# Narrow weight blocks as three rounded products beside the wide chunks, and new lists for the heads' steps

## The diff under test

The order of blocks becomes one wide block with two narrow ones throughout, and the order of pieces becomes one wide chunk, then two narrow chunks. Narrow chunks are split into high and low parts like wide ones, through four buffers instead of two, prepared three pieces ahead; each slice takes three rounded products with the window's own two parts. `own` and its scaling are gone; VectorE reads the narrow results out of the accumulators with the scale in the same pass, instead of ScalarE. The index units run beside the convolution blocks, four a piece over twelve wide chunks; the top-k steps are spread over chosen pieces, and the gates come in the last wide chunks. ORDER and FIRST_ORDER become written lists with the same names of steps, and `weave` and `in_turn` are gone.

```diff
-    order = [("keys", 0, C_KI), ("kv", 0, C_K)]
-    order += [("index", j, C_QI + j * P) for j in range(8)]
-    order += [("kv", j, C_K + j * P) for j in range(1, 4)]
+    order = [("keys", 0, C_KI)]
+    for j in range(2 * KV):
+        order += [("kv", j, C_K + j * P), ("index", 2 * j, C_QI + 2 * j * P), ("index", 2 * j + 1, C_QI + (2 * j + 1) * P)]
...
-        own = sbt("own", [P, KT, OWNX])
-        RAW = 6
-        wH = [sbt(f"wH{i}", [P, CK, P], F32R) for i in range(2)]
-        wL = [sbt(f"wL{i}", [P, CK, P], F32R) for i in range(2)]
+        RAW, PARTS, AHEAD = 6, 4, 3
+        wH = [sbt(f"wH{i}", [P, CK, P], F32R) for i in range(PARTS)]
+        wL = [sbt(f"wL{i}", [P, CK, P], F32R) for i in range(PARTS)]
...
-        narrow_bank, rel_bank = bank[3:5], bank[5:8]
+        square_bank, narrow_bank, rel_bank = bank[5:8], (bank[5], bank[7]), (bank[3], bank[4], bank[6])
...
-        pieces = []
-        for s, (kind, j, _) in enumerate(BLOCKS):
-            pieces += [("wide", s, c) for c in range(NCH)] if s in WIDE else [("narrow", s, 0)]
+        pieces = [("wide", 0, c) for c in range(NCH)]
+        for s in WIDE[1:]:
+            beside = [("narrow", n, c) for n in (s + 1, s + 2) for c in range(NCH)]
+            for c in range(NCH):
+                pieces += [("wide", s, c)] + beside[2 * c:2 * c + 2]
+        assert len(pieces) == NCH * len(BLOCKS)
+        piece_of = {(s, c): i for i, (_, s, c) in enumerate(pieces)}
+        steps_after = np.cumsum([3 if kind == "wide" and c == NCH - 1 else 1 for kind, _, c in pieces]).tolist()
...
+        UNITS_AT, UNIT_PIECES = 4, 12
...
+        index_from = FIRST_CONV * NCH
+        selects_from = piece_of[WIDE[FIRST_CONV + UNIT_PIECES // NCH], 0]
+        select_pieces = [i for i in range(selects_from, len(pieces)) if (i - selects_from) % 12 in ((2, 3, 4, 5, 7) if pieces[i][1] < WIDE[FIRST_CONV + H] else (2, 3, 4, 5, 7, 8))][:SELECTIONS]
+        gates_from = (FIRST_CONV + 13) * NCH
...
-                        old, oc = divmod(n - RAW, NCH)
-                        if old in WIDE:
-                            sp.wait_ge(low_ready, wide_of(old) * NCH + oc + 1)
-                        else:
-                            sp.wait_ge(narrow_steps, narrow_of(old) * NCH + oc + 1)
+                        sp.wait_ge(low_ready, n - RAW + 1)
...
-                for k in range(KT):
-                    pool.wait_ge(window_low, k + 1)
-                    pool.tensor_tensor(own[:, k, :], hH[:, k, TOK - OWNX:].bitcast(F32), hL[:, k, TOK - OWNX:].bitcast(F32), ALU.add).then_inc(own_whole, 1)
-                    if k in FIRST_CHUNKS:
-                        low_part(FIRST_CHUNKS.index(k))
...
+                def low_part(n):
+
+                    pool.wait_ge(high_ready, n + 1)
+                    pool.tensor_tensor(wL[n % PARTS][:, :, :], raw[slot(n)][:, :, :], wH[n % PARTS][:, :, :].bitcast(F32), ALU.subtract).then_inc(low_ready, 1)
...
+                def high_part(n):
                     act.wait_ge(raw_loaded[slot(n)], 16 * (n // RAW + 1))
-                    if m >= 2:
-
-                        act.wait_ge(wide_steps, steps_when_used(m - 2))
-                    nc.scalar.activation(wH[m % 2][:, :, :], raw[slot(n)][:, :, :], ACT.Copy).then_inc(high_ready, 1)
+                    if n >= PARTS:
+
+                        act.wait_ge(piece_steps, steps_after[n - PARTS])
+                    nc.scalar.activation(wH[n % PARTS][:, :, :], raw[slot(n)][:, :, :], ACT.Copy).then_inc(high_ready, 1)
...
-                def narrow_block(s):
-                    kind = BLOCKS[s][0]
-                    o = narrow_of(s)
-                    back, width = (0, OWNX) if kind == "own_conv" else (BACK, OWN)
-                    if o < 2:
-                        pe.wait_ge(evacuated, 4 + o)
-                    else:
-                        pe.wait_ge(narrow_out, o - 1)
-                    for c in range(NCH):
-                        n = s * NCH + c
-                        if o == 0:
-                            pe.wait_ge(own_ready, c + 1)
-                        pe.wait_ge(raw_loaded[slot(n)], 16 * (n // RAW + 1))
-                        for k in range(CK):
-                            kk = c * CK + k
-                            last = pe.matmul(narrow_bank[o % 2][:, 0:width], raw[slot(n)][:, k, :], own[:, kk, back:], start=kk == 0, stop=kk == KT - 1)
-                        last.then_inc(narrow_steps, 1)
+                        last.then_inc(piece_steps, 1)
+
+                def narrow_chunk(s, c):
+
+                    o, n = narrow_of(s), piece_of[s, c]
+                    low, high = wL[n % PARTS], wH[n % PARTS]
+                    a = TOK - (OWNX if BLOCKS[s][0] == "own_conv" else OWN)
+                    into = narrow_bank[o % 2][:, 0:TOK - a]
+                    if c == 0:
+                        if o < 2:
+                            pe.wait_ge(meaned, 1)
+                        else:
+                            pe.wait_ge(narrow_out, o - 1)
+                    pe.wait_ge(low_ready, n + 1)
+                    for k in range(CK):
+                        kk = c * CK + k
+                        pe.matmul(into, low[:, k, :], hH[:, kk, a:], start=kk == 0, stop=False)
+                        pe.matmul(into, high[:, k, :], hL[:, kk, a:], start=False, stop=False)
+                        last = pe.matmul(into, high[:, k, :], hH[:, kk, a:], start=False, stop=kk == KT - 1)
+                    last.then_inc(piece_steps, 1)
...
-                def own_conv(j):
-                    n = stored_number(NARROW[8 + 2 * j])
-                    dve.wait_ge(narrow_out, 8 + 2 * j + 1)
+                def narrow_evacuate(s):
+                    kind, j, _ = BLOCKS[s]
+                    o, n = narrow_of(s), stored_number(s)
+                    of = narrow_bank[o % 2]
+                    dve.wait_ge(piece_steps, steps_after[piece_of[s, NCH - 1]])
+                    if kind == "index":
+                        V.tensor_tensor(qi[:, j, :], of[:, 0:OWN], inv_rms[:, OWN_FROM:], ALU.mult).then_inc(narrow_out, 1)
+                        return
                     if n >= 2:
                         dve.wait_ge(own_stored[n % 2], 16 * (n // 2))
+                    if kind != "own_conv":
+                        V.tensor_tensor(oy[n % 2][:, 0:OWN], of[:, 0:OWN], inv_rms[:, OWN_FROM:], ALU.mult).then_inc(narrow_out, 1)
+                        return
+                    V.tensor_tensor(obuf[:, 0:HIST + P], of[:, BACK - HIST:BACK + P], inv_rms[:, OWN_FROM - HIST:SEQ], ALU.mult)
+                    V.tensor_copy(obuf[:, HIST + P:2 * HIST + P], cw[:, j, 0:HIST])
+                    V.tensor_tensor(obuf[:, 2 * HIST + P:], of[:, BACK + P:OWNX], inv_rms[:, SEQ:], ALU.mult).then_inc(narrow_out, 1)
+                    dve.wait_ge(narrow_out, o + 1)
+                    V.tensor_copy(own_tails[:, j, 0, :], obuf[:, P:P + HIST])
+                    V.tensor_copy(own_tails[:, j, 1, :], obuf[:, OWN_IN - HIST:])
                     convolve(oy[n % 2][:, :], obuf, j, OWN_OUT, oconvolved)
...
-ORDER = weave(
-    (0.078, 0.554, D_STEPS), (0.072, 0.892, E_STEPS), (0.634, 0.993, F_STEPS), (0.144, 0.613, N_STEPS), (0.000, 0.760, A_STEPS), (0.601, 0.981, U_STEPS), (0.080, 0.366, P_STEPS), (0.610, 0.610, [("D_mask", 2), ("D_mask", 3)]), (0.036, 0.150, steps("D_keys", 2)), (0.052, 0.802, O_STEPS))
-
-FIRST_ORDER = weave((0.0, 0.1, [("R_rows", 0)]), (0.0, 0.4, N_STEPS), (0.3, 0.6, V_STEPS), (0.4, 1.0, A_STEPS))
...
+ORDER = [
+    ("D_keys", 0), ("D_keys", 1), ("A_logits", 0), ("D_gram", 0), ("E_read", 0), ("D_decay", 0), ("A_bias", 0), ("O_part", 0), ("D_gram", 1),
+    ("E_state", 0), ("D_product", 0), ("P_square", 0), ("A_logits", 1), ("D_decay", 1), ("A_bias", 1), ("E_read", 1), ("U_queries", 0), ("D_gram", 2),
...
+FIRST_ORDER = [
+    ("N_turn", 0), ("V_turn", 0), ("N_turn", 1), ("N_turn", 2), ("V_turn", 1), ("N_turn", 3), ("V_turn", 2), ("N_turn", 4), ("N_squares", 0),
+    ("V_turn", 3), ("N_norms", 0), ("A_logits", 0), ("A_bias", 0), ("A_logits", 1), ("A_bias", 1), ("A_max", 0), ("A_exp", 0), ("R_rows", 0),
+    ("N_gates", 0), ("A_turn_p", 0), ("A_turn_p", 1), ("V_turn", 4), ("A_values", 0), ("A_scale", 0), ("A_turn_o", 0),
+]
```

More of the change, by code:

```diff
@@ L227, in project_window, with wide_number @@
             units += [("sample", hd, 0) for hd in (2 * m, 2 * m + 1)]
-        UNITS_AT = 6
-        index_from = [i for i, p in enumerate(pieces) if p[0] == "wide" and p[1] == WIDE[2]][0]
-        EACH = 1
+        UNITS_AT, UNIT_PIECES = 4, 12
         SELECTIONS = -(-SAMPLE_TOP // 8) + -(-PROMPT_TOP // 8) + 3
-        gates_from = index_from + 28 + -(-SELECTIONS // EACH)
+        def wide_number(i):
+            kind, s, c = pieces[i]
+            return WIDE.index(s) * NCH + c if kind == "wide" else -1
+        index_from = FIRST_CONV * NCH
+        selects_from = piece_of[WIDE[FIRST_CONV + UNIT_PIECES // NCH], 0]
```

(97 more changed lines are left out.)

106 lines of the change are left out of this document (44 added, 62 removed).

## What the kernel has to compute

```python
def _layer(x, conv_state, delta_state, past_k, past_v, past_ki,
           norm_w, w_in, conv_w, a_log, dt_bias, gnorm_w, w_out):
    ...
    h = _rmsnorm(x, norm_w)
    q_a, k_a, v_a, z_a, q_i, k_i, w_i, qkv_b, z_b, a_b, b_b = _split_proj(h @ w_in)
    ...
    o_a = _dsa_attention(q_a.reshape(B, T, KV_HEADS_A, GROUP_A, HEAD_DIM_A),
                         q_i.reshape(B, T, IDX_HEADS, IDX_DIM), w_i * IDX_SCALE,
                         k_all, v_all, ki_all, P)
    o_a = o_a * jax.nn.silu(z_a)
    conv_out, new_conv = _causal_conv(qkv_b, conv_state, conv_w)
    ...
    o_b, s_new = _gated_delta(q_b, k_b, v_b, g, beta, delta_state, min(CHUNK, T))
    ...
    y = x + jnp.concatenate([o_a, o_b], axis=-1) @ w_out
```

## The kernel as it stood

| | before |
|---|---|
| median time of three runs | 1231.15 us |
| span of the profiled execution, slowest core | 1240.9 us (others from 1207.7) |
| PE busy | 1068.2 us (86%) |
| PE weight load busy | 986.5 us (80%) |
| DVE busy | 508.4 us (41%) |
| ACT busy | 306.1 us (25%) |
| POOL busy | 310.5 us (25%) |
| mean granted TensorE clock, core 0 | 0.952 |
| mean DMA rate | 107 GB/s |

### One profiled run, no edit

The page is one execution under the profiler, slowest core; times in us unless marked ns, Lnnn a source line. Parts: engine busy times, 40 slices in busy tenths (PEclk is TensorE's granted clock), DMA queues, the critical chain, the costliest instruction groups (busy, mean ns, idle before and its releaser), DMA issues. The chain is left out here.

```text
span 1240.9 us, 18873 instructions; the slowest of 8 cores (1207.7 to 1240.9 us)
## 1 busy us (share of the span) xinstructions
PE 1068.2 (86%) x7503; PEld 986.5 (80%) x7503; DVE 508.4 (41%) x980; ACT 306.1 (25%) x760; POOL 310.5 (25%) x453
## 2 busy tenths in 40 slices
PE   5988999999899999989998997466788778787967
PEld 4787777989899999989998997355677667677867
DVE  4730245156767771212222222153555565542312
ACT  5610233101111111111310111334443454320101
POOL 3410111211111111111111111127456445640012
PEclk9998999999999999999999999678999999989989
DMA  7748311344534343444444343812022111135471
GB/s 199 180 115 212 89 45 38 98 100 119 125 114 115 107 105 99 121 123 127 117 112 116 118 124 97 251 58 70 8 65 64 28 54 56 28 82 156 115 276 39
DMA packets 86955, 132.28 MB, mean 107 GB/s; under 512 B 28700, under 2 KB 41540, under 8 KB 86740
## 3 DMA queue, kind: packets, MB, share of 16 engines
q1 hardware_dynamic: 78580, 117.16, 34.6%
q10 hardware_dynamic: 8288, 13.91, 3.4%
HBM read 113.34 MB, written 17.70 MB: 106 GB/s over the span
## 5 line engine op out<-in xcount | busy, mean ns | idle before, releaser
L519 PE MATMUL bank<-hH,wL 128*128 128x344 f32 (+1 forms) x960 | 314.4, 328 | 28.2 <-POOL wL L342 28.2
L520 PE MATMUL bank<-hL,wH 128*128 128x344 f32 (+1 forms) x960 | 312.5, 326 | 0.0
L521 PE MATMUL bank<-hH,wH 128*128 128x344 f32 (+1 forms) x960 | 310.4, 323 | 0.0
L342 POOL TENSOR_TENSOR wL<-region,wH 128x512 fp32r<-128x512 f32 x84 | 110.2, 1313 | 592.2 <-ACT wH L366 591.9
L519 PEld LDWEIGHTS bank<-hH,wL 128*128 128x128 f32 x960 | 183.8, 191 | 36.1 <-POOL wL L342 32.4
L520 PEld LDWEIGHTS bank<-hL,wH 128*128 128x128 f32 x960 | 183.8, 191 | 0.1
L521 PEld LDWEIGHTS bank<-hH,wH 128*128 128x128 f32 x960 | 183.6, 191 | 0.0
L542 PE MATMUL bank<-own,region 128*128 128x144 f32 (+1 forms) x1280 | 168.6, 292 | 12.0 <-DMA region<-in_w_in 11.1
L542 PEld LDWEIGHTS bank<-own,region 128*128 128x128 f32 x1280 | 164.4, 194 | 15.0 <-DMA region<-in_w_in 8.1
L653 DVE TENSOR_TENSOR region<-bank,inv_rms 128x344 f32<-128x344 f32 (+1 forms) x47 | 24.0, 518 | 318.5 <-PE bank L521 304.4
L366 ACT ACTIVATE wH<-region 128x512 fp32r<-128x512 f32 x84 | 52.7, 629 | 273.5 <-PE bank L521 191.8
(11 more groups left out here) (276 smaller groups left out, 1647.8 us busy)
## 6 DMA issues: line engine op xcount, KB each, us to landing
region<-in_w_in SPq DMA_DIRECT2D x244, 256.0 KB, 4.3
wide_scratch<-region ACTq DMA_DIRECT2D x16, 521.5 KB, 3.9
region<-in_x_T SPq DMA_DIRECT2D x16, 520.0 KB, 6.1
shared_yv<-in_w_out SPq DMA_DIRECT2D x10, 512.0 KB, 5.6
shared_yk<-in_w_out SPq DMA_DIRECT2D x10, 512.0 KB, 4.9
shared_decays<-sums_scratch SPq DMA_DIRECT2D x8, 576.0 KB, 4.3
shared_yk<-wide_scratch SPq DMA_DIRECT2D x8, 521.5 KB, 4.3
shared_yv<-wide_scratch SPq DMA_DIRECT2D x8, 521.5 KB, 4.8
```

What stands on the lines that cost most here:

```text
L342: pool.tensor_tensor(wL[m % 2][:, :, :], raw[slot(s * NCH + c)][:, :, :], wH[m % 2][:, :, :].bitcast(F32), ALU.subtract).then_inc(low_read ...
L519: pe.matmul(o, wL[m % 2][:, k, :], hH[:, kk, a:b], start=first, stop=False)
L520: pe.matmul(o, wH[m % 2][:, k, :], hL[:, kk, a:b], start=False, stop=False)
L521: last = pe.matmul(o, wH[m % 2][:, k, :], hH[:, kk, a:b], start=False, stop=end)
```

## Expected

TensorE was taken to bound the projection, through its matmul issue rate and few idle microseconds. The terms summed as 1231 - 28 (stalls) + 8 (narrow products) - 6 (lists) = 1205 us, range 1165 to 1250.

## Measured

Change in run time: -3.4%.

The kernel after takes 1192.63 us (median) beside 1232.41 us for the kernel before on the same chip: the ratio is 0.9661, with a 95% interval of 0.9615 to 0.9708. It is 3.4 per cent faster, where 1205 us was forecast. The ratio leaves out one of the four executions after, 1227.17 us, in which the cores of one half of the chip had a lower granted clock than the others (0.925 to 0.955 against 0.961 to 0.967).

A forecast was written before the change was run, and what follows sets the result against it.

The forecast's parts named there:

- The direction: Whole kernel: faster by over 1% at chance 0.62, within 1% at 0.18, slower by over 1% at 0.20.
- Narrow rounded products: Projection: 48 rounded products of 144 columns replace 32 issues, about 4.1 us a block; 40 blocks cost some 8 us more.
- Stalls: Projection: TensorE's waits before wide products (low part) and narrow ones (weights) are removed, some waits return; 28 us gained.
- two releasers: Projection: stalls of 28.2 us before wide products for the low part and 11.1 us before narrow ones for weights.
- The lists: After some 810 us, where TensorE is busy for 79 us of 100: the new lists gain 6 us.
- The rival: Projection: weight loads hold narrow products at 120 ns; 40 blocks cost 75 us, about 1272 us; slower by over 1%: 0.20.

## Looking back

### Why the prediction came out near, and on what it stood wrongly

The main cause of the outcome is the new order of the heads' steps. With the two lists put into the old kernel and nothing else, it ran at 0.9525 of the time before (0.945 to 0.9601). With the whole new projection and the old lists it ran at 1.0035 (0.9996 to 1.0075). The stretch of the heads, from the first gram product (keys with keys) to the last, fell from 276.2 to 227.0 us in the mean of eight cores, and the rest of the kernel stood 6 us longer.

The prediction said 1205 us: 28 us less from stalls in the projection, 8 us more for the narrow products, 6 us less from the lists. The direction and the range held, but no term had its size. The projection, forecast 20 us shorter, came out 5 us longer, since its two terms were too small by 19 us of gain and 44 us of loss; the lists, forecast at 6 us, gave 49 us and covered this. That the sum came near is luck. With 52 us for the narrow products and its other terms as they stood, it would have said 1249 us, slower than before.

- **Narrow rounded products, 8 us forecast, 52 us measured.** This step failed in its price of one product. It took one column a cycle and 15 to 25 ns on top, 75 to 85 ns for 144 columns, and its 8 us are the upper end of that; at 75 ns a block would have cost less than the old 3.9 us. The runs give about 0.11 us a product, an estimate from issue counts, and in the whole block: with one plain product a slice put back (the low part of the window left out) the projection's last narrow product started at 708.9 us instead of 761.2 us, 52.3 us over 40 blocks of 48 products, which with the old block's 3.9 us makes 5.2 us a block. With the columns cut from 144 to 72 in 14 of 16 slices (the other columns left out) the rate stayed: 719 issues in 100 us against 720. The prediction's rival, 120 ns held by weight loads, was near in its price. That the weight load is what holds the product is argued, not shown; shown is that the columns don't, and, as all weights were still split in the kernel with plain products, that the splitting doesn't. The Trainium skill, page "TensorE: Matmul & The Clock Gate", section "LDWEIGHTS (loading the stationary operand)", gives a load the number of its columns divided by 1.2, in ns. By that rule a load of 128 columns takes an estimated 107 ns, and this case's spacing of 0.11 us agrees; its trace shows a single load as 191 ns long, each overlapping the next.
- **Stalls, 28 us forecast, 47 us measured.** The mechanism was right in that TensorE's waits for weights and for low parts ended. Whether the new order did this or the four buffers for parts, filled three pieces ahead, was not tried; they came together. Only the size was off. The new order with plain products ended the projection 47.1 us sooner. The prediction counted two releasers (28.2 and 11.1 us on core 0) and took 28 us of them, since some waits would return. They didn't: from 50 us to the last narrow product TensorE idled for 36.3 us before, 3.9 us with the new order and plain products, and 1.5 us in the kernel after (means of eight cores), and from 200 to 700 us all that ScalarE, GpSimd and VectorE took over stayed hidden behind TensorE. The prediction also left out the clock: in the same part the mean grant was 0.989 before and 1.00 after, and lowest in the burst of narrow blocks, 0.89 from 90 to 120 us on core 0. How the 15 us beyond the idle divide was not tried by itself.
- **The start of the heads, not forecast.** From the last narrow product to the first gram product it took 44.7 us before and 49.1 us with the new projection and the old lists, 40.1 us with the new lists alone and 45.5 us with the whole change. So the new projection costs about 5 us there with either pair of lists, and the lists win about 4 us. The trace has a reason for a part of the cost: VectorE reads the last narrow result only at 766.08 us, behind the 3.99 us of the last convolution, where TensorE was done some 3 us before; ScalarE used to do this at once. That this makes up the 5 us was not tried by itself.
- **The lists, 6 us forecast, 49 us measured.** This is the step that failed most. The prediction read "TensorE is busy for 79 us of 100" after 1000 us and gave the lists a token sum. In the gram stretch TensorE idled for 56.5 us in the mean, and the new lists took it down to 21.8 us; another 14.5 us came because the same matmuls were busy for 205.2 us instead of 219.7 us, of which the clock explains a part. In the stretch the granted clock was 0.91 to 0.94 by core before and 0.94 to 0.96 after. So a bound on the idle part was there to be read: 56.5 us on the busiest engine, in a stage where every other engine was busy for 56 per cent of the time or less (VectorE 154, ScalarE 120, GpSimd 149 us of 278).
- **The rival.** It put 75 us on the narrow products and 1272 us on the whole. The real surcharge was 52 us, and stalls (47 us) and lists (49 us) together paid for it nearly twice.

What inside the lists carries the gain could be bounded but not divided. Three gaps of the recurrence closed again cost 13.6 us of the stretch; filled in the old list they gave nothing (ratio 0.9995), and on one core TensorE then waited 16.4 us for the results of the moved steps. In the one of these waits that was followed up, VectorE had other steps of the list ahead of the moved one. Putting back the solve steps, the norm and attention steps, or the gram steps alone cost 27, 42 and 117 us of the stretch, so that a mixture of the two lists was as slow as the old one or slower (ratios 0.9983, 1.0014 and 1.064). The last of these is no price of the gram steps alone: it also put GpSimd's block inverse and two masks ahead of the next head's norms, an order that neither original list has, and VectorE then waited 85.0 to 87.8 us in 7 waits for the norms, against 6.4 us in the kernel after. The list works as a whole. Which rule was used to write it, and whether it is the best one, stays open.

### What to carry to other kernels

When a stage's busiest engine idles for a fifth of it and no other engine is near its own limit, the order of issue can be worth a large part of that idle time (here 35 of 56.5 us, and 14.5 us of shorter busy time with it); take the whole idle time as the size at stake, not the longest wait in the list. One list followed by all engines has to be changed as one: test whole lists, since a step moved for one engine comes late on another, and look at every engine's order, GpSimd's too, before a mixed list is read as a price. Price a short matmul by its own measured rate, not by its columns, and take one run that halves the columns before trading one product for three.

### What the runs showed of the hardware that was not expected

- A rounded (float32r) product with 128 weight columns left every 0.11 us with 144 and with 72 moving columns (720 and 719 issues in 100 us, from which the 0.11 us is estimated), while one with 344 columns took 0.158 us. Three narrow ones cost more than the two issues of a plain float32 product, whose 144 columns took 0.12 us an issue.
- The granted clock of the heads' stretch fell with worse lists, though not in step with the sum of idle time: by core 0.94 to 0.96 with 21.8 us and with 32.0 us idle, 0.90 to 0.93 with 35.7 us, 0.86 to 0.90 with 48.7 us, 0.91 to 0.94 with 56.5 us, 0.80 to 0.83 with 118.5 us. The same matmuls were then busy for 205.2, 208.6, 218.7, 219.9, 219.7 and 225.2 us. Each is a mean over parts at 2.4 and parts at 1.2 GHz. The Trainium skill, page "TensorE: Matmul & The Clock Gate", section "HAM oscillation — how this bites in real kernels", tells of kernels that fall back to the half clock between waits; the slowest of these runs, with waits of up to 20.2 us and a granted clock of 0.80 to 0.83, agrees with it.
- VectorE's convolution step over 1043 elements took 1306 ns in the mean before (none over 1309 ns) and 1760 ns after (1305 to 2227 ns; 62.7 and 84.5 us in all), while GpSimd's subtractions in the same stage grew from 110.2 to 335.0 us. The step itself is the same. That the two get in each other's way was not tried by itself; TensorE had no idle from 200 to 700 us, so it cost nothing there.
